# A mixer's convolution: shift matrices on TensorE, or transfers inside SBUF and sums on VectorE

## The chip, the cores and the metric

The program runs on one core of a Trainium2 chip. Its time is the device time of one execution, in microseconds. The kernel before takes 2501.04 us (median of 3 runs, 2498.94 to 2502.89). Five engines each work through a list of instructions of their own: TensorE (PE; its weight loads stand apart as PEld), VectorE (DVE), ScalarE (ACT), GpSimd (POOL) and SyncE (SP). They wait for each other on semaphores. SP does nothing here but issue transfers (DMA); "SPq" in a row is such an issue.

## The reference

Two blocks of two layers work on 256 tokens of 1024 channels, in float32. The change lies in the mixer of the first block, which runs twice, once in each of its layers:

```python
def _causal_depthwise_conv(z, w):            # w: 3 x 512, one row for each distance
    return lax.conv_general_dilated(z, w[:, None, :], window_strides=(1,),
        padding=[(CONV_WIDTH - 1, 0)], dimension_numbers=("NWC", "WIO", "NWC"),
        feature_group_count=z.shape[-1])

def _mixer(u, w_in, conv_w, gk_w2, gk_b, gla_norm_w, w_out):
    proj = jnp.einsum("bsd,de->bse", u, w_in)
    c_b, c_c, c_h, q, k, v, g, g_low = jnp.split(proj, IN_SPLITS, axis=-1)
    y_conv = c_b * _causal_depthwise_conv(c_c * c_h, conv_w)
    ...                                      # gated linear attention over q, k, v, g gives y_gla
    y = jnp.concatenate([y_conv, y_gla], axis=-1)
    return jnp.einsum("bse,ed->bsd", y, w_out)
```

With z = c_c * c_h, the convolution is z[s] w[2] + z[s-1] w[1] + z[s-2] w[0] for token s and each of 512 channels, with zeros ahead of the first token.

## The kernel before, in words

Tokens lie on the 128 partitions, in two tiles t = 0, 1 of 128 tokens. One token back is therefore one partition up, and the first tokens of tile 1 need the last partitions of tile 0.

The mixer's step is called `gla` in the plan. Its input product runs over six chunks of 512 columns of `w_in`, each in four pieces; piece q of chunk c is called step p = 4c + q here, from 0 to 23. For each piece ScalarE rounds 128x1024 weights (`l_hi`, L2204), VectorE takes the rest (`l_lo`, L2908), and TensorE does 12 products of 512 columns. Two pairs of tiles `l_hi`, `l_lo` alternate, so ScalarE rounds piece p when TensorE has done with piece p - 2. Behind its piece each engine does what the function `between` gives it for that step. The chunks come in the order q and k, v, c_c, c_h, g, c_b (`GLA_CHUNKS`). VectorE reads a chunk out in the second step after its last piece: z is formed at step 17 (L3635), g's bank is released at step 21 (L3638, after ScalarE's silu, L2605), and c_b is multiplied with the convolution behind step 24 (L3641).

The convolution before: at steps 18 to 20 VectorE multiplies z with the three rows of the weights, tile by tile (`conv_terms`, L3553, L3555, L3557). At steps 20 and 21 TensorE multiplies the two older terms with 128x128 matrices of zeros and ones (`conv_sum`: `shift1` and `shift2` move rows inside a tile, `cross1` and `cross2` from tile 0 to tile 1) into the PSUM tensor `A`. At steps 22 and 23 VectorE adds the newest term (`conv_read`, L3563). The matrices are columns of `con`, which SP loads at the start.

Behind step 23 VectorE takes the rests of four pieces of `w_out` (`out_rest`, L3625) and of the gated half of y (`gla_half_lo`, L3291). Then TensorE starts on the output product (`mixer_out`). ScalarE may round two of those four pieces only when the convolution is summed, since they lie where its terms lay. In layer 0 TensorE also adds up one row of the modulation weights (`A<-down,small`, one megabyte loaded by SP at L779 into one of two slots of `down`) at 16 of the steps, among them 17, 18, 19, 21, 22 and 23; VectorE then forms `ada_rows` (L2919), GpSimd writes them out and reads them back (L2740, L2743), and VectorE folds them into the norm (L3328).

The order is written out by hand. SP's list for a mixer is `MIXER_LOADS`: the loads sorted by a due time. It issues each when its own wait is over, and what stands behind it waits with it.

Of the kernel before, what the change touches and what calls it, by code (L numbers as in the profile page):

```python
# [25 lines left out]
ALU = mybir.AluOpType  # L26
# [3 lines left out]
P = 128  # L30
S = 256
T = S // P
# [3 lines left out]
CONV = 512  # L36
WIDTH = 3
# [88 lines left out]


def mixer_loads(at):

    order = [(4 * (c - 2) + 2 * h, 0, ("chunk", c, h)) for c in range(8) for h in range(2)]  # L130
    order += [(at[i - 2] if i >= 2 else -4 + i, 1, ("ada", i, 0)) for i in range(len(at))]
    return [load for _, _, load in sorted(order, key=lambda item: item[:2])]

# [10 lines left out]
_col = 0  # L144
for _name, _w in (("ident", P), ("shift1", P), ("shift2", P), ("cross1", P), ("cross2", P), ("cum", P),
                  ("suffix", P), ("tri", P), ("ones", P), ("open", P), ("causal", P), ("slots", P), ("chunks", 2), ("experts", EXPERTS),
                  ("cos", T * ROPE // 2), ("sin", T * ROPE // 2), ("minushalf", T * HEADS), ("filled", 8)):
    CONST_COLS[_name] = (_col, _col + _w)
    _col += _w
# [3 lines left out]
def constants():  # L153

    c = np.zeros((P, NCONST), np.float32)
    j, i = np.meshgrid(np.arange(P), np.arange(P), indexing="ij")
    same = j // CHUNK == i // CHUNK

    def put(name, value):
        a, b = CONST_COLS[name]  # L160
        c[:, a:b] = value

    put("ident", j == i)
    put("shift1", j == i - 1)
    put("shift2", j == i - 2)
    put("cross1", j == i - 1 + P)
    put("cross2", j == i - 2 + P)
    put("cum", same & (j <= i))
    put("suffix", same & (j > i))
    put("tri", j <= i)  # L170
    put("ones", 1.0)
    put("causal", np.where(i <= j, 0.0, MASKED))
    put("chunks", np.arange(P)[:, None] // CHUNK == np.arange(2)[None, :])
    put("slots", np.arange(P)[None, :])
    put("experts", np.arange(EXPERTS)[None, :])
    half = ROPE // 2
    inv = np.float32(THETA) ** (-np.arange(half, dtype=np.float32) * np.float32(2.0 / ROPE))
    ang = np.arange(S, dtype=np.float32)[:, None] * inv[None, :].astype(np.float32)
    put("cos", np.cos(ang).reshape(T, P, half).transpose(1, 0, 2).reshape(P, T * half))
# [68 lines left out]
def build(nc, I, out):  # L248
# [39 lines left out]
    with ExitStack() as ctx:  # L288
# [284 lines left out]
        gla_y = sem("gla_half_ready")  # L573
        gla_z = sem("conv_terms_ready")
        gla_conv = sem("conv_sums")
        gla_conv_read = sem("conv_sums_read")
        s_ln = sem("ln_params_loaded")
# [167 lines left out]
        def _(sp):  # L745
# [53 lines left out]
            def mixer_half(l, c, half, n):  # L799
# [9 lines left out]
                if half:  # L809
                    released.append((lo_ready, n.lo + 4 * c + 4))  # L810
                    state_w["w"] = w + 1

            def load_up(slot, gate, up, at):
                gv = wide[slot][:, :].rearrange("p (k h f) -> p k h f", k=KD, h=2)
# [7 lines left out]
            for index, (kind, arg, n, _) in enumerate(steps):  # L822
# [3 lines left out]
                elif kind == "gla":  # L826
                    for what, at, half in MIXER_LOADS[arg]:
                        if what == "chunk":
                            mixer_half(arg, at, half, n)
                        elif arg:  # L830
                            if at < 2:
# [111 lines left out]
        def _(pe):  # L943
# [833 lines left out]
            for index, (kind, arg, n, before) in enumerate(steps):  # L1777
# [73 lines left out]
                elif kind == "gla":  # L1851
# [88 lines left out]

                    def conv_sum(t):

                        pe.wait_ge(gla_z, T * arg + t + 1)
                        pe.wait_ge(gla_normed, T * arg + t + 1)
                        o = A[:, 1 - t, :]
                        mm(o, C("shift1"), z1[:, t, :], True, False)
                        if t:
                            mm(o, C("cross1"), z1[:, t - 1, :], False, False)
                            mm(o, C("cross2"), proj[:, t - 1, C_H:C_H + CONV], False, False)
                        mm(o, C("shift2"), proj[:, t, C_H:C_H + CONV], False, True).then_inc(gla_conv, 1)  # L1950

                    def between(c, q):
# [28 lines left out]
                        if p == 16:  # L1981
                            heads_out(1)
                        if p == 20:
                            conv_sum(0)
                        if p == 21:
                            conv_sum(1)
                        if p == 22:
# [832 lines left out]
        def _(dve):  # L2820
# [653 lines left out]
            for index, (kind, arg, n, before) in enumerate(steps):  # L3474
# [14 lines left out]
                elif kind == "gla":  # L3489
# [57 lines left out]

                    def conv_terms(t, which):

                        zc = proj[:, t, C_C:C_C + CONV]  # L3550
                        if which == 0:
                            dve.wait_ge(g_read, n.g + 6 + t + 1)
                            V.tensor_tensor(proj[:, t, C_H:C_H + CONV], zc, convw[:, 0, :], ALU.mult)  # L3553
                        if which == 1:
                            V.tensor_tensor(z1[:, t, :], zc, convw[:, 1, :], ALU.mult)  # L3555
                        if which == 2:
                            V.tensor_tensor(zc, zc, convw[:, 2, :], ALU.mult).then_inc(gla_z, 1)  # L3557

                    def conv_read(t):

                        dve.wait_ge(gla_z, T * arg + t + 1)
                        dve.wait_ge(gla_conv, T * arg + t + 1)
                        V.tensor_tensor(proj[:, t, C_B:C_B + CONV], A[:, 1 - t, :], proj[:, t, C_C:C_C + CONV], ALU.add) \  # L3563
                            .then_inc(gla_conv_read, 1)

                    def between(c, q):
# [4 lines left out]
                        if p == 22:  # L3571
                            conv_read(0)
                        if p == 23:
                            conv_read(1)
                        if p == 6:
# [3 lines left out]
                        if p == 10:  # L3579
                            link(V.memset(state, 0.0))  # L3580
                        if p == 11:
                            masked(0)
                            masked(1)
# [10 lines left out]
                        if p == 18:  # L3594
                            dve.wait_ge(s_gla, 32 * (arg + 1))
                            conv_terms(0, 0)
                            conv_terms(0, 1)
                            mean_square(0)
                        if p == 19:
                            conv_terms(0, 2)  # L3600
                            mean_square(1)
                            normed(0)
                        if p == 20:
                            conv_terms(1, 0)
                            conv_terms(1, 1)
                            conv_terms(1, 2)
                            normed(1)
                        if p == 22:
                            for t in range(T):
# [18 lines left out]
                    def read_out(c, b):  # L3628
# [10 lines left out]
                        if at == 0:  # L3639
                            dve.wait_ge(gla_conv_read, T * arg + b + 1)  # L3640
                            return V.tensor_tensor(src[:, b, 0:CONV], gla_bank(c, b), dst, ALU.mult)  # L3641
# [210 lines left out]
```

## Time and profile before

| | |
|---|---|
| median of 3 runs | 2501.04 us (2498.94 to 2502.89) |
| profiled execution, first to last instruction | 2495.6 us |
| TensorE busy | 2394.5 us, 96% |
| VectorE busy | 1735.9 us, 70% |
| ScalarE busy | 1300.2 us, 52% |
| steps 17 to 23 of the mixer of layer 0 | about 110 to 147 us |
| the same of layer 1 | about 457 to 488 us |

The profiled execution has a time of its own only as this span. The runs' times lie 3 to 7 us above it, for what lies ahead of the first instruction and behind the last. The page of the profile gives shares of the whole span; what a change in the mixers does is read from the timelines of the two stretches, 30 to 40 us each.

### The profile page before, as it was taken

The page shows a single profiled execution, that of the slowest core. Times are in us where ns is not written, and L with a number is a line of the kernel's source. Part 1 is how long each engine was busy: PE and PEld are TensorE (multiplying, and loading weights), DVE is VectorE, ACT ScalarE, POOL GpSimd, SP SyncE. Part 2 cuts the span into 40 slices and gives each one's busy share as a digit, 9 for nine tenths or more (in the row PEclk, how much of TensorE's full clock was granted, in tenths as well). Part 3 has the DMA queues.
Part 4 walks back from the last instruction along what each step waited for, and adds up shares of the span by engine and source line. Part 5 has one row for each costly group of instructions (what it writes and reads, how often), then busy time and mean ns, then how long its engine had stood idle before and what let it go on. Part 6 is the DMA issues. An engine that isn't in the chain of part 4 may idle for free.

```text
span 2495.6 us, 31286 instructions
## 1 busy us (share of the span) xinstructions
PE 2394.5 (96%) x11472; PEld 1926.7 (77%) x11472; DVE 1735.9 (70%) x1986; ACT 1300.2 (52%) x1661; POOL 100.3 (4%) x135
## 2 busy tenths in 40 slices
PE   7999998999999999999998999989999999999997
PEld 3667875768888888888886888878877887887885
DVE  2577775789999999999987446675467453556556
ACT  2334433448877777878873433554344343444442
POOL 1001001000000000000001000000000000000001
PEclk9999999999999999999998999999999999999998
DMA  9869866549999989989986563355536553337550
GB/s 365 303 212 314 311 228 230 181 165 391 393 320 363 393 307 379 377 319 382 364 310 201 176 210 127 118 183 201 202 127 205 194 194 103 125 106 245 202 185 34
DMA packets 316383, 608.09 MB, mean 244 GB/s; under 512 B 15105, under 2 KB 154401, under 8 KB 309602
## 3 DMA queue, kind: packets, MB, share of 16 engines
q1 hardware_dynamic: 306432, 564.27, 63.8%
q0 software_dynamic: 9552, 41.13, 4.6%
q8 instruction: 75, 1.23, 0.2%
q10 hardware_dynamic: 274, 1.05, 0.1%
q14 instruction: 50, 0.41, 0.0%
HBM read 605.31 MB, written 1.08 MB: 243 GB/s over the span
## 4 chain that ended last, share of the span: by engine, by line
PE 86%; DVE 7%; ACT 3%; DMA 2%; issue 1%; POOL 1%; DVEq 0%; ACTq 0%
PE G L962 49%; PE A L962 30%; PE TB L962 4%; DMA down<-in_ada_w 1%; DVE w_lo L2947 1%; PE TB L1449 1%; POOL small L2755 1%; PE TB L984 1%; PE TB L1558 1%; DMA down<-in_moe_w_down 1%; DVE small L3385 1%; ACT probs L2177 0%; DVE x_tok L3397 0%; DVE u_lo L3291 0%; DVE small L2879 0%
## 5 line engine op out<-in xcount | busy, mean ns | idle before, releaser
L962 PE MATMUL G<-w_hi,u_hi 128*128 128x512 f32 x1592 | 622.6, 397 | 10.5 <-DVE w_lo L2947 6.6
L962 PE MATMUL G<-w_hi,u_lo 128*128 128x512 f32 x1592 | 612.2, 391 | 0.7 <-DVE u_lo L3291 0.7
L962 PE MATMUL G<-w_lo,u_hi 128*128 128x512 f32 x1592 | 612.3, 390 | 0.0
L2988 DVE TENSOR_TENSOR w_lo<-wide,w_hi 128x1024 fp32r<-128x1024 f32 x352 | 415.5, 1221 | 13.2 <-ACT w_hi L2245 3.8
L2245 ACT ACTIVATE w_hi<-wide 128x1024 fp32r<-128x1024 f32 x352 | 371.2, 1062 | 90.1 <-PE G L962 41.7
L962 PEld LDWEIGHTS G<-w_hi,u_hi 128*128 128x128 f32 x1592 | 298.9, 188 | 75.6 <-DVE w_lo L2947 10.4
L962 PEld LDWEIGHTS G<-w_hi,u_lo 128*128 128x128 f32 x1592 | 299.1, 188 | 66.1 <-DVE u_lo L3291 1.5
L962 PEld LDWEIGHTS G<-w_lo,u_hi 128*128 128x128 f32 x1592 | 299.9, 188 | 59.8
L962 PE MATMUL A<-w_hi,hidden_hi 128*128 128x512 f32 x772 | 301.4, 390 | 0.0
L962 PE MATMUL A<-w_hi,hidden_lo 128*128 128x512 f32 x772 | 300.7, 390 | 0.0
L962 PE MATMUL A<-w_lo,hidden_hi 128*128 128x512 f32 x772 | 300.5, 389 | 0.0
L2947 DVE TENSOR_TENSOR w_lo<-wide,w_hi 128x1024 fp32r<-128x1024 f32 x220 | 259.3, 1219 | 21.9 <-ACT w_hi L2235 21.7
L2235 ACT ACTIVATE w_hi<-wide 128x1024 fp32r<-128x1024 f32 x220 | 224.6, 1053 | 38.9 <-PE G L962 15.2
L2988 DVE TENSOR_TENSOR w_lo<-down,w_hi 128x1024 fp32r<-128x1024 f32 x176 | 212.9, 1223 | 32.4 <-ACT w_hi L2245 25.4
L2245 ACT ACTIVATE w_hi<-down 128x1024 fp32r<-128x1024 f32 x176 | 185.0, 1063 | 44.3 <-PE G L962 28.9
L3175 DVE TENSOR_TENSOR hidden_lo<-TB,hidden_hi 128x512 fp32r<-128x512 f32 x50 | 34.6, 691 | 241.7 <-ACT hidden_hi L2377 241.7
L962 PEld LDWEIGHTS A<-w_hi,hidden_lo 128*128 128x128 f32 x772 | 145.0, 188 | 30.3
L962 PEld LDWEIGHTS A<-w_hi,hidden_hi 128*128 128x128 f32 x772 | 145.0, 188 | 29.6
L962 PEld LDWEIGHTS A<-w_lo,hidden_hi 128*128 128x128 f32 x772 | 145.0, 188 | 29.4
L2908 DVE TENSOR_TENSOR l_lo<-wide,l_hi 128x1024 fp32r<-128x1024 f32 x72 | 87.9, 1224 | 112.8 <-ACT l_hi L2204 112.6
L2377 ACT ACTIVATE hidden_hi<-TB 128x512 fp32r<-128x512 f32 x50 | 29.9, 599 | 254.7 <-PE TB L1449 254.7
L2204 ACT ACTIVATE l_hi<-wide 128x1024 fp32r<-128x1024 f32 x72 | 75.8, 1056 | 138.4 <-PE TB L962 70.2
(447 smaller groups left out, 3175.1 us busy)
## 6 DMA issues: line engine op xcount, KB each, us to landing
down<-in_moe_w_down SPq DMA_DIRECT2D x176, 512.0 KB, 8.9
wide<-in_ffn_w_in SPq DMA_DIRECT2D x88, 1024.0 KB, 7.6
wide<-in_moe_w_gate SPq DMA_DIRECT2D x160, 512.0 KB, 8.9
wide<-in_moe_w_up SPq DMA_DIRECT2D x160, 512.0 KB, 9.4
down<-in_ffn_w_out SPq DMA_DIRECT2D x44, 1024.0 KB, 8.5
down<-in_ada_w SPq DMA_DIRECT2D x28, 1024.0 KB, 6.9
wide<-in_w_in SPq DMA_DIRECT2D x24, 1024.0 KB, 7.4
ada_row<-in_ada_w POOLq DMA_DIRECT2D x16, 1024.0 KB, 6.6
```

Of the source, the lines that this page charges most:

```text
L962: return nc.tensor.matmul(o, lhsT, rhs, start=start, stop=stop, skip_group_check=True)
L984: last = nc.tensor.transpose(TB[:, tg % 2, b * P:(b + 1) * P], block_in, ident)
L1449: last = nc.tensor.transpose(TB[:, (n.tg + j) % 2, f * S + t * P:f * S + (t + 1) * P], hid[:, 0, t, tok(f)], ident)
L1558: last = nc.tensor.transpose(TB[:, unit % 2, tok(f)], gated[:, unit % 2, tok(f)], ident)
L2204: nc.scalar.activation(ring[p % depth], wide[w % RW][:, q * 1024:(q + 1) * 1024], ACT.Copy) \
L2235: nc.scalar.activation(to[:, :], raw, ACT.Copy).then_inc(hi_ready, 1)
L2245: nc.scalar.activation(w_hi[at % RING][:, :], raw, ACT.Copy).then_inc(hi_ready, 1)
L2377: nc.scalar.activation(hth[:, :], TB[:, (n.tg + j) % 2, :], ACT.Copy).then_inc(act_ready, 1)
L2908: V.tensor_tensor(l_lo[at][:, :], wide[(n.w + slots[c]) % RW][:, q * 1024:(q + 1) * 1024], l_hi[at][:, :].bitcast(F32), ALU.subtract).then ...
L2947: V.tensor_tensor(w_lo[to][:, :], raw, w_hi[to][:, :].bitcast(F32), ALU.subtract).then_inc(lo_ready, 1)
L2988: V.tensor_tensor(w_lo[at % RING][:, :], raw_piece(n, at)[0], w_hi[at % RING][:, :].bitcast(F32), ALU.subtract).then_inc(lo_ready, 1)
L3175: V.tensor_tensor(htl[:, :], TB[:, (n.tg + j) % 2, :], hth[:, :].bitcast(F32), ALU.subtract) \
```

## The change

At step 10 VectorE clears the first row of `z1` and the first two of the columns C_H of `proj` (`conv_rows`). When z is there (`g_read`), SP issues four transfers from SBUF to SBUF (`shift_rows`): z one row down into `z1`, its last row of tile 0 to the first row of tile 1; z two rows down into C_H, with two rows across. At step 18 VectorE multiplies z with w[2]; at steps 20 and 21, after all four transfers, the shifted rows with w[1] and w[0]; at steps 22 and 23 it adds up. Both tiles are done in one instruction. TensorE's products, the four matrices and the semaphores for them are gone.

```diff
+CONV_AT = 16
+
 def mixer_loads(at):
...
+    order += [(CONV_AT, 2, ("conv", 0, 0))]
...
-for _name, _w in (("ident", P), ("shift1", P), ("shift2", P), ("cross1", P), ("cross2", P), ("cum", P),
+for _name, _w in (("ident", P), ("cum", P),
...
+            def shift_rows(n):
+
+                z, z2 = proj[:, :, C_C:C_C + CONV], proj[:, :, C_H:C_H + CONV]
+                sp.wait_ge(g_read, n.g + 8)
+                for by, dst in ((1, z1), (2, z2)):
+                    sp.dma_start(dst[by:P], z[0:P - by]).then_inc(conv_shifted, 16)
+                    sp.dma_start(dst[0:by, 1, :], z[P - by:P, 0, :]).then_inc(conv_shifted, 16)
...
-                    def conv_sum(t):
-
-                        pe.wait_ge(gla_z, T * arg + t + 1)
-                        pe.wait_ge(gla_normed, T * arg + t + 1)
-                        o = A[:, 1 - t, :]
-                        mm(o, C("shift1"), z1[:, t, :], True, False)
-                        if t:
-                            mm(o, C("cross1"), z1[:, t - 1, :], False, False)
-                            mm(o, C("cross2"), proj[:, t - 1, C_H:C_H + CONV], False, False)
-                        mm(o, C("shift2"), proj[:, t, C_H:C_H + CONV], False, True).then_inc(gla_conv, 1)
...
-                        if p == 20:
-                            conv_sum(0)
-                        if p == 21:
-                            conv_sum(1)
...
+                    def conv_term(back):
+
+                        z = (proj[:, :, C_C:C_C + CONV], z1, proj[:, :, C_H:C_H + CONV])[back]
+                        to = (proj[:, :, C_B:C_B + CONV], z1, proj[:, :, C_H:C_H + CONV])[back]
+                        if back == 0:
+                            dve.wait_ge(g_read, n.g + 8)
+                        else:
+                            dve.wait_ge(conv_cleared, arg + 1)
+                            dve.wait_ge(conv_shifted, 64 * (arg + 1))
+                        V.tensor_tensor(to, z, convw[:, WIDTH - 1 - back, :].unsqueeze(1).to_broadcast([P, T, CONV]),
+                                        ALU.mult).then_inc(conv_scaled, 1)
+
+                    def conv_add(back):
+
+                        dve.wait_ge(conv_scaled, 3 * arg + back + 1)
+                        if back == 2:
+                            dve.wait_ge(gla_conv_read, T * arg + 1)
+                        total = proj[:, :, C_B:C_B + CONV]
+                        V.tensor_tensor(total, total, (z1, proj[:, :, C_H:C_H + CONV])[back - 1], ALU.add) \
+                            .then_inc(gla_conv_read, 1)
...
                         if p == 20:
-                            conv_terms(1, 0)
-                            conv_terms(1, 1)
-                            conv_terms(1, 2)
+                            conv_term(1)
                             normed(1)
+                        if p == 21:
+                            conv_term(2)
```

SP's list in layer 0, from the first half of `w_out` (the load with due time 16) on. `hidden` is the tensor of `z1`, `arena` that of `proj`; the shape is that of the instruction as it is sent, and the last megabytes of modulation weights go to `down`. Before:

```order
L807 DMA wide<-in_w_out 128x4x512 [waits lo_ready]
L779 DMA down<-in_ada_w 128x2048 [waits ada_used]
L807 DMA wide<-in_w_out 128x4x512 [waits lo_ready]
L779 DMA down<-in_ada_w 128x2048 [waits ada_used] x2
L807 DMA wide<-in_w_out 128x4x512 [waits lo_ready]
```

And now:

```order
L808 DMA wide<-in_w_out 128x4x512 [waits lo_ready]
L819 DMA hidden<-arena 127x2x512 [waits g_read]
L820 DMA hidden<-arena 1x16x32
L819 DMA arena<-arena 126x2x512
L820 DMA arena<-arena 2x512
L780 DMA down<-in_ada_w 128x2048 [waits ada_used]
L808 DMA wide<-in_w_out 128x4x512 [waits lo_ready]
```

Four transfers stand between the first half of `w_out` and the next row of modulation weights, on the same queue. The two large ones have 127 and 126 rows of 2 x 512 elements, where every load has 128 rows; the single row was cut into 16 pieces of 32 elements.

VectorE's list at steps 20 to 23 of layer 0, from the weight rest of step 20 on. `hidden` is `z1` again, `arena` with `arena` the columns of `proj`, L3544 the norm of the heads. Before:

```order
L2908 TENSOR_TENSOR l_lo<-wide,l_hi 128x1024 [waits hi_ready]
L3553 TENSOR_TENSOR arena<-arena 128x512 [waits g_read]
L3555 TENSOR_TENSOR hidden<-arena 128x512
L3557 TENSOR_TENSOR arena<-arena 128x512
L3544 SCALAR_TENSOR_TENSOR arena<-A,small,arena 128x128 [waits pool_ready]
L3544 SCALAR_TENSOR_TENSOR arena<-A,small,arena 128x128 x3
L2908 TENSOR_TENSOR l_lo<-wide,l_hi 128x1024 [waits hi_ready]
L3638 COPY small<-arena 1x1 [waits gla_silu_ready,g_done] x2
L2908 TENSOR_TENSOR l_lo<-wide,l_hi 128x1024 [waits hi_ready]
L3563 TENSOR_TENSOR arena<-A,arena 128x512 [waits conv_sums,conv_terms_ready]
L3612 TENSOR_TENSOR arena<-arena 128x512 [waits gla_heads_normed] x2
```

And now:

```order
L2904 TENSOR_TENSOR l_lo<-wide,l_hi 128x1024 [waits hi_ready]
L3558 TENSOR_TENSOR hidden<-hidden,arena 128x1024 [waits conv_rows_shifted,conv_first_rows_cleared]
L3540 SCALAR_TENSOR_TENSOR arena<-A,small,arena 128x128 [waits pool_ready]
L3540 SCALAR_TENSOR_TENSOR arena<-A,small,arena 128x128 x3
L2904 TENSOR_TENSOR l_lo<-wide,l_hi 128x1024 [waits hi_ready]
L3641 COPY small<-arena 1x1 [waits gla_silu_ready,g_done] x2
L3558 TENSOR_TENSOR arena<-arena 128x2x512 [waits conv_rows_shifted,conv_first_rows_cleared]
L2904 TENSOR_TENSOR l_lo<-wide,l_hi 128x1024 [waits hi_ready]
L3567 TENSOR_TENSOR arena<-arena,hidden 128x2x512 [waits conv_terms_scaled]
L3615 TENSOR_TENSOR arena<-arena 128x512 [waits gla_heads_normed] x2
```

Where three products of tile 1 stood, with no wait for a transfer, one stands that waits for all four shifts; the norm of the heads and the weight rests of the steps behind it come after it on VectorE.

## Rows read from the trace of the kernel before

**Rows 1.** The page, part 1: engine, busy us (share), instructions.

```profile
PE 2394.5 (96%) x11472; PEld 1926.7 (77%) x11472; DVE 1735.9 (70%) x1986; ACT 1300.2 (52%) x1661; POOL 100.3 (4%) x135
```

**Rows 2.** Chain of waits, layer 1, steps 20 on: start us, us, what.

```profile
473.58 1.72 PE A L962 x4
475.30 2.73 PE G L962 x12
478.04 3.45 PE A L962 x8
481.58 0.69 DVE arena L3563
...
488.29 2.99 PE A L962 x12
```

**Rows 3.** Timeline, VectorE, layer 0: start us, us, line, count [idle before <-releaser].

```profile
84.74 1.23 DVE L2908 TENSOR_TENSOR l_lo<-wide,l_hi 128x1024 fp32r<-128x1024 f32 x1 [1.12 <-ACT l_hi L2204]
...
125.16 0.69 DVE L3553 TENSOR_TENSOR arena<-arena 128x512 f32<-128x512 f32 x1
...
130.37 0.14 DVE L3638 COPY small<-arena 1x1 f32<-1x1 f32 x1 [0.34 <-ACT arena L2605]
...
142.78 2.35 DVE L3625 TENSOR_TENSOR w_lo<-wide,w_hi 128x1024 fp32r<-128x1024 f32 x2
...
148.42 0.69 DVE L2919 TENSOR_TENSOR ada_rows<-A,arena 128x512 f32<-128x512 f32 x1 [0.33 <-PE A L962]
...
159.39 1.23 DVE L3328 SCALAR_TENSOR_TENSOR arena<-arena,ln_params 128x1024 f32<-128x1024 f32 x1 [1.92 <-DMA arena<-ada_kept]
```

**Rows 4.** Timeline, VectorE, layer 1.

```profile
457.86 1.28 DVE L3635 TENSOR_TENSOR arena<-G,arena 128x512 f32<-128x512 f32 x2
...
470.44 0.68 DVE L3553 TENSOR_TENSOR arena<-arena 128x512 f32<-128x512 f32 x1
...
472.25 1.12 DVE L3544 SCALAR_TENSOR_TENSOR arena<-A,small,arena 128x128 f32<-128x128 f32 x4
```

**Rows 5.** Timeline, ScalarE, layer 1: the silu of g.

```profile
473.18 1.09 ACT L2605 ACTIVATE arena<-TB 128x512 f32<-128x512 f32 x2
```

**Rows 6.** Timeline, TensorE, layer 0: the modulation row of step 19.

```profile
126.70 1.07 PE L962 MATMUL A<-down,small 128*32 128x512 f32 x8
```

**Rows 7.** Issues of SP's lines L779 and L807, and the latter's landing.

```profile
L779 SPq DMA_DIRECT2D down<-in_ada_w x1: 328/328/328, 120.0 to 120.0; - x1
...
L807 SPq DMA_DIRECT2D wide<-in_w_out x1: 367/367/367, 458.0 to 458.0; - x1
DMA to landing us min/median/max: 5.0/5.0/5.0
```

**Rows 8.** Windows: stretch, busy us of each engine (x), PEclk, DMA share, GB/s.

```profile
117.90:118.80 0.90, 0.90 (x5) 0.48 (x3) 0.00 (x0) 0.00 (x0) 0.90 (x1) 1.00 0.06 25
```

**Rows 9.** Transfers in 458 to 464 us, then the queue of ScalarE in 0.6 to 2.4 us.

```profile
DMA packets 528, 1.05 MB, mean 175 GB/s; under 512 B 16, under 2 KB 16, under 8 KB 528
...
q10 hardware_dynamic: 2, 0.00, 0.6%
```

**Rows 10.** All issues by line: KB each, median us to landing.

```profile
out_x<-x_tok SPq DMA_DIRECT2D x2, 512.0 KB, 2.6
con<-in_con SPq DMA_DIRECT2D x1, 845.0 KB, 21.4
hidden<-in_c ACTq DMA_DIRECT2D x1, 4.0 KB
```

**Rows 11.** TensorE after a pause near the start: timeline, then windows as in rows 8.

```profile
36.43 0.29 PE L962 MATMUL G<-u_hi,gla_low_hi 128*16 128x256 f32 x1 [3.05 <-DVE u_lo L3314]
...
37.00:39.00 2.00, 1.94 (x10) 0.94 (x8) 2.00 (x5) 0.90 (x2) 2.00 (x4) 0.50 1.03 285
39.00:41.60 2.60, 2.13 (x14) 1.18 (x12) 2.24 (x4) 2.58 (x4) 0.21 (x1) 0.81 1.08 316
```

**Rows 12.** Timeline, GpSimd, layer 1: the modulation rows read back.

```profile
473.05 1.08 POOL L2743 DMA_DIRECT2D arena<-ada_kept  x2 [3.01 <-DMA ada_kept<-ada_rows]
```

More of the change, by code:

```diff
@@ L163, in constants @@
     put("ident", j == i)
[L164 to L167, printed above, removed]
     put("cum", same & (j <= i))
@@ L573, in build @@
         gla_y = sem("gla_half_ready")
-        gla_z = sem("conv_terms_ready")
-        gla_conv = sem("conv_sums")
-        gla_conv_read = sem("conv_sums_read")
+        conv_cleared = sem("conv_first_rows_cleared")
+        conv_shifted = sem("conv_rows_shifted")
+        conv_scaled = sem("conv_terms_scaled")
+        gla_conv_read = sem("conv_sums_ready")
         s_ln = sem("ln_params_loaded")
@@ L829, in _ @@
                             mixer_half(arg, at, half, n)
+                        elif what == "conv":
+                            shift_rows(n)
                         elif arg:
@@ L3546, in normed, with conv_rows @@
                         last.then_inc(gla_normed, 1)
[L3548 to L3563, printed above, removed]
+                    def conv_rows():
+                        link(V.memset(z1[0:1, 0, :], 0.0))
+                        V.memset(proj[0:2, 0, C_H:C_H + CONV], 0.0).then_inc(conv_cleared, 1)
+                    def conv_term(back):
[14 more added lines that the diff above has]
+                        V.tensor_tensor(total, total, (z1, proj[:, :, C_H:C_H + CONV])[back - 1], ALU.add) \
                             .then_inc(gla_conv_read, 1)
@@ L3571, in between @@
                         if p == 22:
-                            conv_read(0)
+                            conv_add(1)
                         if p == 23:
-                            conv_read(1)
+                            conv_add(2)
                         if p == 6:
@@ L3580, in between @@
                             link(V.memset(state, 0.0))
+                            conv_rows()
                         if p == 11:
@@ L3595, in between @@
                             dve.wait_ge(s_gla, 32 * (arg + 1))
-                            conv_terms(0, 0)
-                            conv_terms(0, 1)
+                            conv_term(0)
                             mean_square(0)
                         if p == 19:
-                            conv_terms(0, 2)
                             mean_square(1)
@@ L3639, in read_out @@
                         if at == 0:
-                            dve.wait_ge(gla_conv_read, T * arg + b + 1)
+                            dve.wait_ge(gla_conv_read, T * arg + T)
                             return V.tensor_tensor(src[:, b, 0:CONV], gla_bank(c, b), dst, ALU.mult)
```

## The prediction, made before the changed kernel was run

> **What bounds the kernel now.** I read the page's shares first: TensorE is busy for 96% of the span [rows 1], so its work in the mixers should cost its own length, unless a wait ends last there. The chain of waits tells which it is. In layer 1 the shift products stand in the chain with 1.72 us at step 20 and 3.45 us at step 21 [rows 2], 5.17 us in all; then it passes to VectorE, whose sum L3563 begins at 481.58, and comes back to TensorE with the output product at 488.29. So TensorE bounds steps 17 to 23, and VectorE's train of rests the hand-over behind them. In layer 0 VectorE forms `ada_rows` at 148.42, and the rows, written out and read back, hold up L3328 at 159.39 for 1.92 us [rows 3]; this VectorE path, not only TensorE, sets the end of that mixer.
>
> **What is removed.** TensorE loses 2 x 5.17 = 10.3 us of products. The constants lose 4 x 128 columns, 256 KB of 845 KB [rows 10]. The loads at the start keep the queue full; one engine moves 25 GB/s [rows 8] (the share of 0.06 there is one of sixteen engines), sixteen 400 GB/s, so the start gains 0.7 us.
>
> **What VectorE does instead.** Before, eight instructions of 512 columns, 0.60 us each in a row (a pair takes 1.28, the last one 0.68 [rows 4]). Now five of 1024 columns; a pair of 1024 takes 2.35 with 1.22 for the last, so 1.13 each [rows 3]. That is 5.7 for 4.8 us per mixer. The two clears at step 10 touch one and two partitions; behind step 10 VectorE waits 1.12 us for ScalarE [rows 3], and I cost them at nothing (up to 1 us per mixer if that cover were gone).
>
> **What the transfers cost.** No row shows a transfer with 127 rows. Every load shown here has 128; one of a megabyte leaves 528 packets, 512 of data and 16 small ones [rows 9], one for each engine with its 8 rows. The load of c, one row of 4 KB, left 2 packets on ScalarE's queue [rows 9, 10]: one of data and one small, so one engine. A transfer is thus shared out by its rows. 128 rows go evenly to 16 engines; 127 is prime and goes evenly only to one (126 to 14, 9 rows each). The list of instructions points the same way: the single row was cut into 16 x 32, the 127 rows were left.
>
> The Trainium skill states this in "DMA: Bandwidth & Descriptors", section "Why a DMA increments its semaphore by 16 and not by 1": the engines used are the largest number up to 16 that divides the slowest dimension of both sides, and 127 partitions are its example for one engine. The packets of the two loads agree with it; no run here shows 127 rows yet. By an even split over 16 engines the change would gain, by the page's rule it loses what the sum below says.
>
> So the ends for 127 rows (127 x 2 x 2048 = 520,192 bytes) are 2.6 us, as for 512 KB with all engines [rows 10], and 520,192 / 25 GB/s = 20.8 us on one [rows 8]. I take 20.8, for the packets and the prime. The 126 rows add 36,864 bytes on that engine, 1.5 us. What SP issues behind has a sixteenth of its bytes on the same engine and in the same queue, and lands after it.
>
> **Layer 0.** The queue is full until about 118.8, when the last engine ends [rows 8]. The shifts take that engine until 118.8 + 20.8 + 1.5 = 141.1; VectorE has stood at step 20 since 125.16 [rows 3]. Behind the shifts comes the modulation row issued at 120.0 [rows 7], its share 65,536 bytes, 2.6 us: it is there at 143.7. TensorE wanted it at 126.70 [rows 6] and pauses for 17 us. After a pause of 3.05 us TensorE's granted clock was at 0.50, the level of 1.2 GHz, and 0.81 in 39.0 to 41.6, that is half for 1.0 us more; so half from 36.43 to 40.0 [rows 11], a loss of 1.8 us. Step 20 then ends at 143.7 + 1.07 [rows 6] + 2.73 [rows 2] + 1.8 = 149.3. ScalarE's rounding for step 22 takes 1.1 (1024 columns, as its two halves in [rows 5]): 150.4. VectorE follows without a gap: weight rests of steps 22 and 23, two sums, four rests of `w_out`, 8 x 1.13, and six of 0.60 (two gated heads, two halves of `gla_half_lo`, two of c_b): 12.6. `ada_rows` starts at 163.0 in place of 148.42: +14.6 us.
>
> **Layer 1.** No modulation row is awaited here. The load ahead was issued at 458.0 and landed at 463.0 [rows 7]. GpSimd's two reads at 473.05 [rows 12], 512 KB each, put 65,536 bytes on the same engine, 2.6 us. The shifts land at 463.0 + 20.8 + 2.6 + 1.5 = 487.9; VectorE is at step 20 by 470.44 [rows 4]. Behind the wait stand, without a gap, eleven of 1.13 (two terms, three weight rests, two sums, four rests of `w_out`), the norm of the heads 1.1 [rows 4], the copies 0.2 and four of 0.60: 16.1, and 0.3 to the output product, 504.3. TensorE restarts at 487.9 + 1.13 + 1.1 + 1.13 = 491.3 at half the clock, ends step 21 at 495.8, and ScalarE has the last rounding at 496.9, 0.8 after VectorE could take it. So 505.1 in place of 488.29: +16.8 us.
>
> **Sum.** 14.6 + 16.8 - 0.7 = +30.7 us. The profiled execution has a span of 2495.6, 5.4 under the median of the runs; on the median, 2501.0 + 30.7 = 2531.7, rounded to 2531.
>
> **Rivals.**
> B, faster: the 127 rows are spread over all engines and land in time. z is formed at 459.1 in layer 1 [rows 4] and awaited at 470.44 at the earliest; with the queue free from 463.0, two transfers of 2.6 are there by 468.2. Then TensorE's 5.17 are free, and VectorE's train decides. Layer 0: the copies that wait for ScalarE end at 130.5 [rows 3]; nine of 1.13 and six of 0.60 follow, and 0.3 for ScalarE's rounding: `ada_rows` at 144.6, -3.8. Layer 1: silu ends at 474.3 [rows 5]; 0.2, nine of 1.13, four of 0.60 and 0.3 give 487.4, -0.9. With the start -5.4: 2495.6; if VectorE gave nothing back, -11.0: 2490. For it speaks that the loads use all engines; against it the one-row load and the prime.
>
> C, about as before: the 127 rows go to a few engines, or to one that is partly hidden. It decides from the landing: up to 470.4 in layer 1 (11.3 us after z) nothing is lost; each us after it costs one in each mixer. With landings 4 to 9 us late, against the gains of B, -5.4 + 2 x 4 to 2 x 9 = +3 to +13: 2504 to 2514. Nothing shown speaks for it but the unknown.
>
> That the change doesn't do what it says isn't likely: TensorE's products are gone from its list.
>
> **How the numbers follow.** Forecast 0.80, B 0.12, C 0.08. The forecast's own range is 2515 to 2546: without GpSimd's share (-2.6), with the full clock (-2.6) and 28 GB/s on one engine (-2 x 2.2) it would be 2522, and I leave 7 us for waits that overlap better; with a fifth less on one engine when both sides are SBUF (+2 x 5.2 and 1.3 more for the shares behind), 2543. The range of 2506 to 2546 adds most of C and leaves out B. A measurement can tell about 0.2%, 5 us, from no change. B lies near that bound: faster 0.07, same 0.05. C: same 0.03, slower 0.05. In all faster 0.07, same 0.08, slower 0.85.
>
> **What would show it.** Right: VectorE waits some 16 us at the first shifted term in each mixer, for a transfer; the 127 rows take over 20 us to land, and in that time the DMA share is near 0.06 at 25 GB/s; in layer 0 TensorE waits about as long for the modulation row, at step 19, and its clock falls to half after it. Wrong: the 127 rows land within 8 us and VectorE passes step 20 without a wait; then the rival B holds and VectorE's train, not TensorE, is on the chain from step 21 to the output product. The term for layer 0 is wrong if the modulation row overtakes the shifts.

## The result and the profile after

The changed kernel took 2537.92 us (median of 4 runs, 2535.27 to 2540.55), the kernel before in the same comparison 2499.99 (2498.26 to 2502.89): 1.0151 of it, 95% interval 1.0138 to 1.0163, some 38 us slower. The profiled execution has a span of 2537.4 us, 41.8 more than that of before; its mean granted clock is 0.977 in place of 0.988.

The page, part 1, of the changed kernel shows that the products did go: TensorE has 24 instructions fewer than in [rows 1]. Its busy time is all the same about what it was, since part of the rest ran at half clock, and VectorE is busy for only 3.1 us more. What was added is mostly waiting.

```profile
PE 2395.5 (94%) x11448; PEld 1930.1 (76%) x11448; DVE 1739.0 (69%) x1984; ACT 1300.7 (51%) x1661; POOL 100.3 (4%) x135
```

The chain of waits of the changed kernel in layer 0, from VectorE's products of z on (columns as in [rows 2]; L819 moves the 127 or 126 rows, L820 the row or two at the seam):

```profile
109.39 1.30 DVE arena L3638 x2
...
110.71 0.91 SPq L819
...
111.67 17.09 SPq L820
...
128.81 0.98 SPq L819
...
129.84 0.64 SPq L820
...
130.53 13.92 DMA down<-in_ada_w
...
144.49 1.93 PE A L973 x8
146.42 4.70 PE G L973 x12
```

Read it from the top: z is ready at 110.7 and SP issues the 127 rows in 0.91 us. The issue behind it, of one row, takes 17.09: SP itself stands still, not only the engine that moves the rows. The modulation row, issued at 120.0 before [rows 7], goes out at 130.53 and is there 13.92 us later. In layer 1 the same hold stands in the chain, and then the second pair of transfers:

```profile
480.52 0.83 SPq L819
...
481.40 14.94 SPq L820
...
496.38 0.97 SPq L819
...
497.39 13.35 DMA arena<-arena
...
514.29 5.09 PE G L973 x12
```

Transfers of the changed kernel from 112 to 128 us, 0.4 us a column: the queue empties, and then one engine moves 26 GB/s, where [rows 8] had 25 for one. SP stands still up to 128.76, and in that time the one engine never does.

```profile
DMA  9999899999731110000000000000000000000000
GB/s 410 410 451 384 333 384 425 404 399 404 302 118 51 51 46 26 26 26 26 26 26 26 26 26 26 26 26 26 26 26 26 26 26 26 26 26 26 26 26 26
```

The same from 136 to 150 us, 0.35 us a column. SP has issued the modulation row and two more megabytes, all engines are at work, and from 142.6 to 146.8 only one of them still is, at 23 to 29 GB/s in most columns:

```profile
GB/s 287 351 374 334 363 415 328 415 468 398 345 404 375 222 129 181 70 47 70 23 23 47 6 29 23 23 29 23 23 29 23 47 164 187 94 211 374 398 421 468
```

The trace also records when each engine's share of a transfer has landed, and this tells what the chain, which goes from issue to issue, doesn't. On the one engine the 127 rows end at 140.30 and the last of the four shifts at 142.09. Of the sixteen shares of the modulation row fifteen are there by 138.14; the sixteenth comes at 144.45, 2.4 us behind that shift, and its 65,536 bytes at 26 GB/s are 2.5 us. So the row waited for its turn on the engine of the 127 rows. SP's standstill made the other fifteen shares late, which nobody missed.

What waits for it, on VectorE of the changed kernel in layer 0 (timeline, as [rows 3]): 17.91 us at the first shifted term; ada_rows at 164.99 in place of 148.42; the residual step at 177.80 in place of 159.39.

```profile
142.18 1.22 DVE L3558 TENSOR_TENSOR hidden<-hidden,arena 128x1024 f32<-128x1024 f32 x1 [17.91 <-DMA arena<-arena]
...
164.99 0.69 DVE L2915 TENSOR_TENSOR ada_rows<-A,arena 128x512 f32<-128x512 f32 x1
...
177.80 1.23 DVE L3324 SCALAR_TENSOR_TENSOR arena<-arena,ln_params 128x1024 f32<-128x1024 f32 x1 [4.53 <-DMA arena<-ada_kept]
```

On TensorE and VectorE of the changed kernel: the modulation row of step 19 ([rows 6]) 18.69 us late. In layer 1 VectorE waits 19.02 us at the first shifted term, and TensorE at step 21 for VectorE, 19.40.

```profile
144.49 1.93 PE L973 MATMUL A<-down,small 128*32 128x512 f32 x8 [18.69 <-DMA down<-in_ada_w]
...
510.84 1.23 DVE L3558 TENSOR_TENSOR hidden<-hidden,arena 128x1024 f32<-128x1024 f32 x1 [19.02 <-DMA arena<-arena]
...
514.29 0.79 PE L973 MATMUL G<-l_hi,u_hi 128*128 128x512 f32 x1 [19.40 <-DVE l_lo L2904]
...
528.86 0.65 PE L973 MATMUL A<-out_hi,gla_half_hi 128*128 128x512 f32 x1 [3.13 <-DVE gla_half_lo L3287]
```

After both pauses the clock is at its lower level, 1.2 GHz (windows, columns as in [rows 8]):

```profile
144.50:146.50 2.00, 2.00 (x9) 0.34 (x9) 2.00 (x4) 0.00 (x0) 0.00 (x0) 0.50 0.07 26
...
516.00:518.00 2.00, 2.00 (x6) 1.51 (x6) 2.00 (x3) 0.00 (x0) 0.00 (x0) 0.50 0.98 374
```

Two stretches measure the mixers in every kernel: layer 0 from the ada_rows of step 14 to the first residual sum into x_tok, layer 1 likewise from the ada_rows of step 8. VectorE's timeline of before, layer 0 and then layer 1:

```profile
99.10 0.69 DVE L2919 TENSOR_TENSOR ada_rows<-A,arena 128x512 f32<-128x512 f32 x1
...
164.37 1.22 DVE L3365 SCALAR_TENSOR_TENSOR x_tok<-x_tok,arena 128x1024 f32<-128x1024 f32 x1
...
421.96 0.68 DVE L2919 TENSOR_TENSOR ada_rows<-A,arena 128x512 f32<-128x512 f32 x1
...
504.34 1.22 DVE L3365 SCALAR_TENSOR_TENSOR x_tok<-x_tok,arena 128x1024 f32<-128x1024 f32 x1
```

That is 65.3 and 82.4 us. All kernels by these stretches (each from its one profiled execution) and by their times, each ratio to the kernel before in the same comparison (2499.6 to 2500.7):

| kernel | median us | ratio to before, 95% | layer 0 | layer 1 |
|---|---|---|---|---|
| before | 2500.0 | | 65.3 | 82.4 |
| changed: 127 rows | 2537.9 | 1.0138 to 1.0163 | 84.5 | 103.2 |
| e1: 112 + 15 | 2496.7 | 0.9979 to 0.9997 | 63.1 | 84.3 |
| e2: 122 + 5 | 2515.5 | 1.0049 to 1.0080 | 73.6 | 89.8 |
| e11: 124 + 3 | 2509.4 | 1.0023 to 1.0042 | 69.3 | 89.2 |
| e3: 127, awaited at the mixer's end | 2529.4 | 1.0109 to 1.0140 | 84.0 | 96.0 |
| e3b: 127, nobody waits | 2531.4 | 1.0109 to 1.0140 | 83.2 | 96.3 |
| e4: 127 by GpSimd | 2544.0 | 1.0161 to 1.0192 | 88.3 | 105.3 |
| e6: e1 + filler | 2495.7 | 0.9976 to 0.9994 | 63.1 | 81.7 |
| e5: e1 + order, both layers | 2498.0 | 0.9987 to 1.0005 | 67.3 | 79.3 |
| e9: e1 + order, layer 1 | 2494.9 | 0.9968 to 0.9987 | 63.3 | 79.3 |
| e10: e9 + rows first | 2492.1 | 0.9954 to 0.9978 | 61.4 | 79.1 |
| e8: before + order | 2507.6 | 1.0017 to 1.0040 | 73.8 | 82.4 |
| e12: before + rows first | 2499.0 | 0.9987 to 1.0004 | 65.4 | 83.5 |

Stretches with the same code differ by up to 1.1 us between executions: layer 1 of e12 is that of before, 83.5 and 82.4. A smaller difference of two stretches tells nothing.

### The profile page after: what moved, and what is told of

Read it like the earlier page. It is cut to its first block, busy times and chain, and to the rows that moved or that the text cites. A ratio compares the mean times of both kernels' runs of the same rounds, so it can differ in the third digit from the quotient of the medians.

```text
span 2537.4 us, 31240 instructions
## 1 busy us (share of the span) xinstructions
PE 2395.5 (94%) x11448; PEld 1930.1 (76%) x11448; DVE 1739.0 (69%) x1984; ACT 1300.7 (51%) x1661; POOL 100.3 (4%) x135
## 4 chain that ended last, share of the span: by engine, by line
PE 82%; DVE 8%; DMA 3%; ACT 3%; SPq 1%; issue 1%; POOL 1%; DVEq 0%; ACTq 0%
PE G L973 49%; PE A L973 28%; PE TB L973 3%; DMA down<-in_ada_w 2%; SPq L820 1%; PE TB L1460 1%; DVE w_lo L2943 1%; POOL small L2751 1%; PE TB L995 1%; PE TB L1569 1%; DVE small L3381 1%; DMA down<-in_moe_w_down 1%; DMA arena<-arena 1%; DVE x_tok L3393 0%; ACT probs L2173 0%
## 5 line engine op out<-in xcount | busy, mean ns | idle before, releaser
L973 PEld LDWEIGHTS G<-w_hi,u_lo 128*128 128x128 f32 x1592 | 299.4, 188 | 65.3 <-DVE u_lo L3287 0.6
L2241 ACT ACTIVATE w_hi<-down 128x1024 fp32r<-128x1024 f32 x176 | 184.9, 1063 | 42.4 <-PE G L973 30.7
L973 PEld LDWEIGHTS A<-w_hi,hidden_lo 128*128 128x128 f32 x772 | 144.9, 188 | 30.3
L973 PEld LDWEIGHTS A<-w_hi,hidden_hi 128*128 128x128 f32 x772 | 144.9, 188 | 29.6
```

The lines of the kernel that those rows point to most:

```text
L973: return nc.tensor.matmul(o, lhsT, rhs, start=start, stop=stop, skip_group_check=True)
L2241: nc.scalar.activation(w_hi[at % RING][:, :], raw, ACT.Copy).then_inc(hi_ready, 1)
```

## Experiments on the number of rows

**e1, an even split.**

```
-  sp.dma_start(dst[by:P], z[0:P - by]) ...
+  for a, b in ((0, 112), (112, P - by)):
+      sp.dma_start(dst[by + a:by + b], z[a:b]) ...
```

> The 127 and the 126 rows are each moved by two transfers, of 112 and of the remaining 15 or 14 rows; all else stays. Theory A (the number of rows decides how many DMA engines carry a transfer, and 127 goes to one): 112 rows go to sixteen engines, all four transfers land within 5 us, VectorE passes step 20 without its 18 and 19 us, SP's next issue isn't held, the modulation row comes in time, and the time is the 2495 of the prediction's rival B (2490 to 2501). Theory B (a transfer from SBUF to SBUF is slow whatever its shape): both waits stay within 3 us of 18 and 19, and the time is 2530 to 2540.

Measured 2496.69 us. SP is free again (its issues in layer 0; L820 and L821 are the shifts here, L780 the modulation row):

```profile
112.27 1.84 SPq L820 DMA_DIRECT2D hidden<-arena  x2
114.16 0.61 SPq L821 DMA_DIRECT2D hidden<-arena  x1
114.81 1.56 SPq L820 DMA_DIRECT2D arena<-arena  x2
116.42 0.66 SPq L821 DMA_DIRECT2D arena<-arena  x1
120.54 0.35 SPq L780 DMA_DIRECT2D down<-in_ada_w  x1
```

VectorE passes step 20 without a wait in both mixers. Each mixer has two transfers more, and the kernel takes some 41 us less: it is the number of rows, not the move inside SBUF. But the gain over before, 3 us, is under the 5.4 of rival B; below.

**e2 and e11, two steps in between.** The same edit for the 127 rows alone, cut at 122 and at 124; the 126 stay whole.

> Only the 127 rows are cut, into 122 and 5; the 126 stay whole. Theory A in its sharp form (the engines used are the largest number up to 16 that divides the rows): 122 goes to two engines, 61 rows or 249,856 bytes each, some 10 us; the DMA throughput while they move is near 50 GB/s; VectorE waits 3 to 5 us at step 20 in layer 0 and 5 to 8 in layer 1; time 2503 to 2515. Rival (any number of rows that doesn't fill sixteen engines evenly goes to one): 122 rows take 20 us on one engine at 25 GB/s, VectorE waits 17 to 19 us in both mixers, time 2533 to 2540. Rival (only the number 127, or odd numbers, are special): no wait, 2495.

> The 127 rows cut into 124 and 3, the 126 whole: the third point of the series with the rows on one engine (2537.9), on two (2515.5) and on sixteen (2496.7). Theory A: 124 rows go to four engines, 126,976 bytes each, some 5 us and 100 GB/s; SP is held for 2 to 4 us in layer 0; VectorE waits 0 to 3 us at step 20 in layer 0 and not at all in layer 1; time 2496 to 2503. Rival (only a full sixteen is free of the hold): 2505 to 2512.

Measured 2515.51 and 2509.38. Transfers of e2 from 112 to 132 us, 0.5 us a column: 41 to 90 GB/s while the 122 rows move, about two engines. SP was held for 7.77 us in layer 0, and the 126 rows went out at 120.75 only. The modulation row came 9.10 us late: fourteen of its shares were there by 130.89, two at 134.51 and 136.41. VectorE waited 8.54 us at step 20, more than expected, and 5.80 in layer 1.

```profile
GB/s 434 393 426 426 393 430 344 410 397 426 393 332 90 82 66 41 49 74 57 51 141 250 258 258 246 303 217 266 213 295 262 250 225 250 246 279 356 328 254 344
```

So 127, 122 and 112 rows behave as one, two and sixteen engines. The Trainium skill, "DMA: Bandwidth & Descriptors", section "Why a DMA increments its semaphore by 16 and not by 1", has the rule behind it (the largest number up to 16 that divides the rows). These runs agree with it: 26 GB/s for 127 rows, 41 to 90 for 122, and for the rows of e1 in layer 1, from 462.8 to 464.4 us with no load moving, 205 to 308 (0.2 us a column).

The landings of e11 show four engines for the 124 rows, as its expectation has it: twelve shares of its modulation row are there by 126.37, the other four from 128.96 to 129.42. But four engines weren't enough. VectorE still waited 3.61 and 4.10 us, TensorE 4.36 for the modulation row, and the time is the rival's. The rival's reason, the hold, isn't what the row waited for: SP stood still for at most 2.73 us behind the 124 rows (two issues) and issued the row 20.85 us behind the stretch's first ada_rows, exactly as in e1, where TensorE waited 0.38. The four engines carry their shares of the transfers around the 124 rows too; how much of the delay is due to those isn't separated.

## Experiments on what the one engine costs

**e3 and e3b, nobody waits.** The 127 rows go to a spare tile, behind the 126; VectorE's term for one token back reads z unshifted (so this term is left out of the convolution).

```
+  for by, dst, done in ((2, z2, conv_shifted), (1, aside, conv_aside)): ...
-  z = (proj[:, :, C_C:C_C + CONV], z1, proj ...
+  z = (proj[:, :, C_C:C_C + CONV], proj[:, :, C_C:C_C + CONV], proj ...
```

> The 127 rows and their last row go to a spare tile, behind the 126 rows in SP's list, and VectorE's term for one token back is formed from z itself, not shifted: nobody waits for the 127 rows, but they move as before. Theory A (two costs: VectorE's wait in layer 1, and in layer 0 the modulation row that SP can't issue until the one engine's ring has room): layer 1 loses its wait of 19 us; in layer 0 VectorE waits for nothing but TensorE still waits 14 to 19 us for the modulation row at step 19; time 2510 to 2520. Rival (VectorE's waits at step 20 are the whole cost, and the modulation row would be covered without them): 2494 to 2501 and no wait of TensorE above 4 us in layer 0.

It took 2529.39, more than expected, but VectorE still waited 10.88 us for the spare tile at the end of layer 1, where I had left a wait; e3b moves that wait to the program's end. That SP waits for room on the one engine is a guess of the expectation; no run shows what it waits for.

> As e3_unawaited, without the wait that VectorE still had for the unused rows at the end of the mixer (10.88 us in layer 1 there). Theory A: layer 1 is free of waits for the shifted rows; in layer 0 TensorE still waits some 19 us for the modulation row, and ada_rows is at 165 as in the changed kernel; time 2514 to 2520. Rival (layer 1 pays for SP's hold as well, for its loads behind come late): 2521 to 2530.

Measured 2531.37: no less, so the wait that was left in e3 cost nothing by itself (layer 1: 96.0 and 96.3), and theory A was wrong for layer 1. Its chain of waits there (L823 and L824 are the shifts):

```profile
482.27 18.59 SPq L824
...
500.90 13.69 DMA wide<-in_w_out
...
514.67 1.06 ACT w_hi L2476
...
515.76 1.96 DVE w_lo L3633 x2
```

SP is held for 18.59 us, the second halves of w_out go out at 500.90 and ScalarE stands 14.7 us for them. By the landings it is again the one engine: fifteen shares of the load that ScalarE waits for are there by 506.55, the sixteenth at 514.59, 2.1 us behind the last of the unread rows on that engine (512.45). In layer 0 the modulation row is 18.56 us late, fifteen shares by 137.50 and the last at 145.91.

So what stands behind the 127 rows in SP's queue costs 83.2 - 65.3 = 17.9 us in layer 0, nearly all of the change's 19.2, and 13.9 of its 20.8 in layer 1, though nobody reads the rows. In the changed kernel that second delay lies hidden beside VectorE's wait of 19.02 us; take the wait away, and it comes out.

**e4, another queue.** The 127 rows are issued by GpSimd, the rest by SP.

```
+  pool.wait_ge(g_read, n.g + 8)
+  pool.dma_start(z1[1:P], proj[:, :, C_C:C_C + CONV][0:P - 1]) ...
```

> The transfer of 127 rows is issued by GpSimd on its own queue, the other three by SP as before. Theory A with one engine whatever the queue: SP isn't held any more (its next issue below 2 us), VectorE still waits 15 to 20 us at step 20 in both mixers, and the modulation row comes with the engine shared between two queues, 3 to 6 us late instead of 18; time 2515 to 2535. Rival (GpSimd's descriptors are spread by another rule, over all sixteen engines): the rows land within 6 us, no wait at step 20, time 2493 to 2503.

Measured 2543.96, the slowest of all and above what was expected. SP isn't held, and the modulation row, which goes out at 121.07 and no longer stands behind the 127 rows in one queue, is 3.77 us late instead of 18.69. But the rows themselves take 39.8 us to land in layer 0 and 31.1 in layer 1; from SP's queue they took 29.6 and 28.6 in the changed kernel (110.71 to 140.30 and 480.52 to 509.11). TensorE and then VectorE in layer 0 of e4:

```profile
131.66 1.06 PE L975 MATMUL A<-down,small 128*32 128x512 f32 x8 [3.77 <-DMA down<-in_ada_w]
```

```profile
152.94 1.22 DVE L3563 TENSOR_TENSOR hidden<-hidden,arena 128x1024 f32<-128x1024 f32 x1 [26.58 <-DMA hidden<-arena]
```

The hold and the place in line therefore belong to the queue that issues, and the one engine to the shape. Of copies issued by GpSimd the same section of the Trainium skill says that some are spread over all sixteen engines even with 127 rows. This one wasn't. Transfers of e4 from 136 to 150 us, 0.35 us a column; from the fifth on it is 26 GB/s in the mean, as much as one engine moved above, and the last shares of loads on that engine (143.53 and 147.41) are in it:

```profile
GB/s 392 392 228 59 18 35 18 35 18 35 35 12 23 35 35 12 23 35 35 12 35 35 12 23 35 35 12 23 35 35 12 23 23 35 23 23 23 35 23 23
```

## Experiments on where the freed time went

**e6, the clock.** In e1 TensorE has no more shift products in layer 1, stands 3.92 us before its output product and runs it at half clock. Before, with the shift products in that place, it stands 0.44 us and the clock stays up. Timelines of before and of e1, then windows, first of before:

```profile
488.29 0.47 PE L962 MATMUL A<-out_hi,gla_half_hi 128*128 128x512 f32 x1 [0.44 <-DVE gla_half_lo L3291]
```

```profile
485.80 0.77 PE L974 MATMUL A<-out_hi,gla_half_hi 128*128 128x512 f32 x1 [3.92 <-DVE gla_half_lo L3288]
```

```profile
488.00:490.00 2.00, 1.71 (x8) 1.44 (x9) 2.00 (x4) 1.01 (x1) 0.00 (x0) 1.00 0.93 251
```

```profile
482.00:484.00 2.00, 0.00 (x0) 0.00 (x0) 2.00 (x3) 2.00 (x4) 0.00 (x0) 1.00 0.51 196
...
488.00:490.00 2.00, 2.00 (x6) 1.56 (x5) 1.00 (x1) 0.00 (x0) 0.00 (x0) 0.50 1.05 408
```

e6 fills the pause with products that nobody reads:

```
+  for i in range(4):
+      mm(A[:, 0, :], C("cum"), con[:, 0:512], i == 0, i == 3)
```

> The split of 112 and 15 or 14 rows, and in layer 1 alone four products of constants with no reader (3.4 us of TensorE at full clock) behind step 23, into a bank that the output product overwrites. It separates the pause from the clock: the work added fills the pause of 3.92 us. Theory A (the clock falls because TensorE stands still): the granted clock stays at 1.00 through the output product, which starts at about the same time but ends 2 to 3 us sooner; time 2492 to 2495. Rival (the clock falls in that stage for another reason): clock 0.50 again and the time 2496 to 2500.

```profile
482.00 3.60 PE L974 MATMUL A<-con 128*128 128x512 f32 x8
...
486.07 0.47 PE L974 MATMUL A<-out_hi,gla_half_hi 128*128 128x512 f32 x1 [0.48 <-DVE gla_half_lo L3295]
```

```profile
488.00:490.00 2.00, 2.00 (x15) 1.75 (x14) 1.28 (x2) 0.48 (x1) 0.00 (x0) 1.00 1.05 408
```

The product starts at the same place of its stretch (65.5 us behind the ada_rows of step 8 in e1, 65.7 here), the clock stays at its upper level of 2.4 GHz, and the stretch of layer 1 is 2.6 us shorter (84.3 to 81.7). By the whole time, 2495.74 against 2496.69, the two can't be told apart; the profile, one execution of each, carries this verdict. The shift products, while they stood there, had kept the pause short and the clock up.

**e5, e9 and e8, the order.** Instead of filling the pause, bring forward what ends it:

```
-  for at in range(4):
-      out_rest(at)
+  out_rest(0)
   for i in range(T):
       lower_half("trs8", ..., i, 2, "gla")
+  out_rest(1)
...                     # out_rest(2) and out_rest(3) behind the products with c_b
```

and ScalarE rounds gla_half_hi ahead of the third and fourth piece of w_out.

> The split of 112 and 15 or 14 rows, and in front of the output product another order: VectorE forms one rest of w_out, then the two halves of gla_half_lo, then the other rests; ScalarE rounds gla_half_hi before the third and fourth piece of w_out. In the split alone TensorE paused 3.92 us in layer 1 before its output product, for gla_half_lo, and ran it at a granted clock of 0.50. Theory A (the split's gain in layer 1 is given back by this pause and the clock after it): the output product starts 2 to 3.5 us sooner, the pause is under 2 us, the clock stays at 1.00, and the next u_lo comes 3 to 5.5 us sooner; time 2489 to 2494. Rival (VectorE's train as a whole is the bound, whatever its order): the pause moves into the product's later pieces, time 2495 to 2499.

Layer 1 gains what was expected, 84.3 to 79.3, the pause falls to 0.52 us; layer 0 loses 4.2, and the whole is no gain: 2498.04, the rival's time for another reason. In layer 0 the loads of the feed-forward are now issued ahead of the read-back of ada_kept (SP 150.82, GpSimd 151.48; in e1 SP 153.80, GpSimd 152.02), and VectorE waits for it, 9.29 us in place of 4.06. The order of issue points to these loads; no run moves them alone.

```profile
160.21 1.22 DVE L3325 SCALAR_TENSOR_TENSOR arena<-arena,ln_params 128x1024 f32<-128x1024 f32 x1 [9.29 <-DMA arena<-ada_kept]
```

> The kernel before, with nothing but the other order in front of the output product. There TensorE waits only 0.44 us for gla_half_lo in layer 1 and not at all in layer 0, so theory A (the order is worth something only where the shift products are gone) expects 2498 to 2500.5, no difference. Rival (the order is a gain by itself): 2494 to 2497.

In the kernel before, the order gives nothing in layer 1 (82.4 both) and costs 8.5 us in layer 0, by the same read-back (10.67 us) and by a wait of VectorE for ScalarE (3.07 us ahead of gla_half_lo): 2507.64, slower than expected. e9 keeps it to layer 1.

> The split of 112 and 15 or 14 rows, with the other order in front of the output product in layer 1 alone; layer 0 is as in the split. From the interval between ada_rows for layer 1's first group and the first residual sum after mixer 1 (132.8 us before, 134.7 in the split, 129.8 with the order in both layers) theory A expects 129 to 131 here, with the read-back of ada_kept in layer 0 waited for as in the split (4 to 5 us, not 9); time 2490 to 2494, ratio 0.996 to 0.998. Rival (the gain of layer 1 is lost further on): 2495 to 2499.

Measured 2494.86, its layer 0 as e1's and its layer 1 as e5's. (The longer stretch that the expectation names measured 131.4; it holds a term of the clock, last section, that the table's doesn't.)

**e10 and e12, the rows first.**

```
   # layer 0, VectorE, behind gla_half_lo and ahead of the products with c_b
+  sum_rows(arg, 2, A[:, 3, :])      # moved up from behind them
```

> As e9_later_order, and in layer 0 VectorE forms ada_rows ahead of the two products with c_b, so that its copy to memory and back is issued 1.2 us sooner. Theory A (the read-back ends layer 0's mixer): VectorE's first residual step there comes 1 to 2 us sooner, time 1 to 2 us under e9_later_order. Rival (the read-back lands with the loads of the feed-forward ahead of it, whenever it is issued): no difference.

> The kernel before, with ada_rows of layer 0 formed ahead of the two products with c_b, the second of the two edits in e10_rows_first. In the kernel before TensorE's last modulation product ends at 148.3 and ada_rows begins at 148.42, so there is nothing to bring forward. Theory A (the room for this edit comes from TensorE's freed products): 2499 to 2503, no difference or a little slower, since the products with c_b now wait for ada_rows. Rival (the edit is a gain by itself): 2496 to 2498.5.

Measured 2492.05 for e10, 0.9966 of before (0.9954 to 0.9978), the fastest of all and 2.8 us under e9, where 1 to 2 were expected; layer 0 gives 1.9 of them (63.3 to 61.4). e12 took 2499.01, no difference. VectorE of e10:

```profile
142.06 0.68 DVE L2921 TENSOR_TENSOR ada_rows<-A,arena 128x512 f32<-128x512 f32 x1
...
154.38 1.23 DVE L3330 SCALAR_TENSOR_TENSOR arena<-arena,ln_params 128x1024 f32<-128x1024 f32 x1 [2.83 <-DMA arena<-ada_kept]
```

The room for the edit is there only once TensorE's products are gone: the change's idea is worth some 8 us, 0.3%, with an even split and another order, and neither alone gets there (e1 -3, e8 +8, e12 none).

## Why the prediction was right, and where its sizes were off

**The 127 rows on one engine: right.** 26 GB/s against 25 taken from [rows 8]; the rows end at 140.30 in layer 0, where the prediction's 118.8 + 20.8 is 139.6; a wait of 17.9 and 19.0 us at the first shifted term where some 16 were forecast. e1 shows that nothing else in the change costs as much.

**The modulation row behind them: right, by the mechanism that it names.** It was put at 143.7 and landed at 144.45. "What SP issues behind has a sixteenth of its bytes on the same engine and in the same queue, and lands after it" is what the landings show: fifteen shares by 138.14, the last 2.4 us behind the shifts. What the prediction didn't have is SP's hold: the row went out at 130.53 and not at 120.0. Neither did it have the halves of w_out, which stand behind the rows in layer 1 and which e3b uncovers. No wait followed here was longer for either, and that the account holds without them is partly luck: had VectorE's wait in layer 1 been shorter, w_out would have set the time.

**The size: 30.7 forecast, 38 by the medians, 41.8 between the two profiles.** Each run's time lies 1.7 to 1.9 us above its own span, and not 3 to 7, as the section on the time before has it. By its span of 2495.6 the profiled execution of before would have taken some 2497.4 (an estimate), 2.6 under its median; that of the changed kernel took 2539.2, 1.3 above. That is the difference between 38 and 41.8. By terms:
- Layer 0, ada_rows: 163.0 less 0.7 of the start was forecast, 164.99 measured, 2.7 more. The row came 1.5 later than that sum has it, and the products behind it took 1.93 + 4.70 = 6.6 us against 5.6: the half clock cost 1.0 more than was taken from the pause of 3.05 us in [rows 11]. It lasted to about 150.1, 5.6 us in place of 3.6.
- Behind ada_rows nothing was forecast to grow; the read-back was waited for 4.53 us against 1.92 [rows 3], 1.8 more at the residual step.
- Layer 1, output product: z was 21.35 later (479.21 against 457.86 [rows 4]), the product 40.57 (528.86 against 488.29 [rows 2]), so 19.2 for 16.8. The landing took 30.3 us from the end of z's products (480.5 to 510.84) where 28.8 was worked out, and what follows it 18.0 in place of 17.2.
- Behind that nothing was forecast either. TensorE stood 3.13 us before the output product and began it at half clock (0.75 in 528 to 530, 0.50 in 530 to 532), and the stretch grew by 20.8, 1.6 more.
- 2.1 us belong to no part of the change (the clock, in the last section).

**The start:** 0.7 forecast, 1.0 between these two profiles (w_out's load is issued at 109.39 against 110.37 before), but it can't be told from chance: the first ada_rows of the table's stretches lies at 97.4 to 100.2 in the kernels with the smaller constants and at 99.1 to 100.4 in the three with the larger.

**Rival B**, had it come: -5.4 was worked out, e1 measured -3. Its layer 0 gives 2.2, its layer 1 loses 1.9 where 0.9 was to be gained. The step that failed there is that TensorE's freed 5.17 us cost nothing: they became a pause, and e6 puts the clock behind it at 2.6. Without it layer 1 stands at 81.7 against 82.4 before, which the scatter can't tell from the 0.9 that was worked out.

## What to carry to other kernels

Count the rows of a transfer that shifts by a row or two, and cut it so that its body fills all engines (112 + 15): one line decided between 1.5% slower and 0.1% faster than before. A transfer on one engine is paid three times, by its reader, by the loads behind it in the same issuer's queue, each of which waits for its share on that engine, and by the clock after the pauses. Removing one wait uncovers the next, so look at the landings of what stands behind the transfer before the reader's wait. Work taken off TensorE is a gain only if TensorE doesn't stand still in its place.

## What was not expected of the hardware

- The issue of the next transfer took 17.09 and 14.94 us on SP behind the 127 rows, 7.77 and 4.91 behind the 122 (two issues together), at most 2.27 behind 112. On GpSimd's queue the issue took 3.65 us and held nobody on SP. What limit SP runs into wasn't tried. None of the waits that are followed here by their landings (changed kernel, e3b, the modulation row of e11) ended with the hold; each ended with the last shares, on the engines that had the 127 or 124 rows.
- The same rows issued by GpSimd landed after 39.8 and 31.1 us, against 29.6 and 28.6 on SP's queue. One engine carried them in both; on GpSimd's queue they shared it with what SP issued after them.
- TensorE's clock doesn't fall at the same place in every execution. At the start of layer 1 it stands 0.96 us in each kernel (to 402.16 before, to 421.87 in the changed one). Before, the windows behind it are at 1.00; in the changed kernel one is at 0.57, and the stretch between the fourth and the fifth ada_rows is 52.5 us long instead of 50.4. Both lengths turn up whatever the kernel: 50.4 in e1, e2, e4, e5, e6, e10 and e12, 52.0 to 52.5 in e3b, e8, e9 and e11. What decides it isn't shown. Before, then changed:

```profile
404.00:408.00 4.00, 4.00 (x22) 2.35 (x21) 0.00 (x0) 1.88 (x3) 0.00 (x0) 1.00 0.40 156
```

```profile
423.00:427.00 4.00, 4.00 (x12) 3.15 (x12) 0.32 (x1) 1.42 (x4) 0.00 (x0) 0.57 0.56 218
```
